# Gated DeltaNet trunk: narrower stationary blocks in the last two levels of the block inverse, and log(beta) in the bias of an exponential

### What does this kernel compute?

```python
kb = kc * bc[..., None]                      # k times beta
lower = jnp.where(strict, jnp.einsum("nbhid,nbhjd->nbhij", kb, kc) * decay, 0.0)
a_mat = lower + jnp.eye(CHUNK)
sol = lax.linalg.triangular_solve(a_mat, rhs, left_side=True, lower=True, unit_diagonal=True)
```

### Which lines change?

Both levels take only those rows and columns of the blocks whose results are read later. In level 5 the stationary block of Y has 96 columns and that of Z has 96 rows and 32 columns, the latter in twice as many matmuls of half the moving width; in level 6 all are 64 wide. The corner of Z is now read from partitions 0 to 31. Beta enters L as log(beta + tiny), added to the bias of ScalarE's exponential, and VectorE's product has one operation per head pair instead of four. A mask that nobody read is dropped.

```diff
 def gates_act2(act):                                   # once
+            nc.scalar.activation(gate_cb[:], gate_b[:], ACT.Ln, bias=eps[:, 2:3])
...
 def gates_dve2(dve):                                   # once
+            nc.vector.tensor_tensor(gate_cb[:], gate_cb[:], gate_c[:], ALU.add)
...
-                nc.scalar.activation(L[:, h, 0], L[:, h, 0], ACT.Exp, scale=-1.0, bias=gate_c[:, 0, row])
-                last = nc.scalar.activation(L[:, h, 1:3], L[:, h, 1:3], ACT.Exp, scale=-1.0, bias=gate_c[:, 1, row])
+                nc.scalar.activation(L[:, h, 0], L[:, h, 0], ACT.Exp, scale=-1.0, bias=gate_cb[:, 0, row])
+                last = nc.scalar.activation(L[:, h, 1:3], L[:, h, 1:3], ACT.Exp, scale=-1.0, bias=gate_cb[:, 1, row])
...
-            nc.scalar.activation(ys[:, a], aux[a][:, 0:T], ACT.Copy).then_inc(gd_act[a], 1)
+            nc.scalar.activation(ys[0:n, a], aux[a][0:n, 0:T], ACT.Copy).then_inc(gd_act[a], 1)
...
-                for b in range(2):
-                    h = 2 * a + b
-                    row = bass.ds(SV * j + h, 1)
-                    nc.vector.scalar_tensor_tensor(L[:, h, 0], aux[a][:, 0:P], gate_b[:, 0, row], L[:, h, 0],
-                                                   ALU.mult, ALU.mult)
-                    last = nc.vector.scalar_tensor_tensor(L[:, h, 1:3].rearrange("p n c -> p (n c)"), aux[a][:, P:3 * P],
-                                                          gate_b[:, 1, row], L[:, h, 1:3].rearrange("p n c -> p (n c)"),
-                                                          ALU.mult, ALU.mult)
-                last.then_inc(gd_dve[a], 1)
+                heads = L[:, 2 * a:2 * a + 2].rearrange("p b n c -> p b (n c)")
+                nc.vector.tensor_tensor(heads, aux[a][:, 0:3 * P].unsqueeze(1).to_broadcast([P, 2, 3 * P]), heads,
+                                        ALU.mult).then_inc(gd_dve[a], 1)
...
-                        last = mm(aux[a][:, 64 * q:64 * q + 64], L[:, h, 2 * t], right, start=True, stop=True)
+                        last = mm(aux[a][0:96, 64 * q:64 * q + 64], L[:, h, 2 * t, 0:96], right, start=True, stop=True)
...
-                        last = mm(aux[a][:, 64 * q:64 * q + 64], L[:, h, 2 * t], XT[:, h, t, 64:P], start=True, stop=True)
+                        last = mm(aux[a][0:64, 64 * q:64 * q + 64], L[:, h, 2 * t, 0:64], XT[:, h, t, 64:P], start=True, stop=True)
...
-        def left_out(mm, a):
+        def left_out(mm, a, level):
+            n, w = (96, 32) if level == 5 else (64, 64)
             for b in range(2):
                 for t in range(TT):
-                    q = 2 * b + t
-                    last = mm(aux[a][:, T + 64 * q:T + 64 * q + 64], X[:, 2 * a + b, t], ys[:, a, 64 * q:64 * q + 64],
-                              start=True, stop=True)
+                    for r in range(64 // w):
+                        c = T + 64 * (2 * b + t) + w * r
+                        last = mm(aux[a][0:w, c:c + w], X[0:n, 2 * a + b, t, 64 * r:64 * r + w], ys[0:n, a, c - T:c - T + w],
+                                  start=True, stop=True)
```

More of the change, by code:

```diff
@@ L23 @@
 NEG = -1e30
+TINY = 1.2e-38
 HEADS0 = 8
@@ L205, in trunk @@
         triu = sb("triu", [P, P])
-        mask_fox = sb("mask_fox", [P, P])
+        gate_cb = sb("gate_cb", [P, TT, V_HEADS])
         vec = sb("vec", [P, NVEC])
@@ L461, in pool_program @@
             select(triu[:], [[1, P]], 0, -1)
-            link(pool.memset(mask_fox[:], 0.0))
-            select(mask_fox[:], [[-1, P]], 0, 1, fill=NEG)
-            for n, v in enumerate((EPS, P * EPS)):
+            for n, v in enumerate((EPS, P * EPS, TINY)):
                 link(pool.memset(eps[:, n:n + 1], v))
@@ L922, in gdn_act @@
                 act.wait_ge(gg_act, 5)
+                act.wait_ge(gg_dve, 4)
                 squares(act, 0)
@@ L960, in gdn_act @@
                 yield from upto(clock, 95 + a - 2)
-                y_copy(act, j, a, P_Y5)
+                y_copy(act, j, a, P_Y5, 96)
             for a in range(SQ):
                 yield from upto(clock, 103 + a)
-                y_copy(act, j, a, P_Y6)
+                y_copy(act, j, a, P_Y6, 64)
             for t, tk, need in ((0, 111, P_U0), (1, 119, P_V1)):
@@ L995, in lt_copy, with y_copy @@
                                  ACT.Copy).then_inc(gd_act[a], 1)
-        def y_copy(act, j, a, need):
+        def y_copy(act, j, a, need, n):
             act.wait_ge(gd_pe[a], NP * j + need)
@@ L1555, in gdn_dve @@
                     low, high = slice(64 * r, 64 * r + 32), slice(64 * r + 32, 64 * r + 64)
-                    last = nc.vector.tensor_scalar(tiles(XT, a)[low, :, high], z[low, :, 32 * r:32 * r + 32], -1.0, None,
-                                                   ALU.mult)
+                    last = nc.vector.tensor_scalar(tiles(XT, a)[low, :, high],
+                                                   z[0:32, :, 32 * r:32 * r + 32], -1.0, None, ALU.mult)
                 last.then_inc(gd_dve[a], 1)
@@ L2086, in gdn_pe @@
                 pe.wait_ge(gd_act[a], NA * j + A_Y5)
-                left_out(mm, a)
+                left_out(mm, a, 5)
             for a in range(SQ):
@@ L2098, in gdn_pe @@
                 pe.wait_ge(gd_act[a], NA * j + A_Y6)
-                left_out(mm, a)
+                left_out(mm, a, 6)
             for a in range(SQ):
@@ L2218 @@
 NARROW_TILES = (((), (), (), range(16)), ((), range(8), range(8, 12), range(12, 16)))
-N_CONST = 9
+N_CONST = 8
 N_CONST_PE = 3
```

### What does the profiler show before the change?

How to read it: one execution, slowest core, us unless ns; L and a number is a source line. 1 busy time by engine, 2 the same in 40 slices (tenths; PEclk the granted TensorE clock), 3 DMA queues, 4 the chain that set the end, 5 groups by cost and what they waited for, 6 DMA issues and landing times. The chain is left out here.

```text
span 2802.2 us, 42581 instructions
## 1 busy us (share of the span) xinstructions
PE 2738.0 (98%) x15859; PEld 2397.6 (86%) x15859; DVE 1888.2 (67%) x2464; ACT 1404.3 (50%) x2139; POOL 525.7 (19%) x475
## 2 busy tenths in 40 slices
PE   8999999999999999999999999989999999999998
PEld 6878888888888888887978879879888888888887
DVE  5899675555555557788688787885766555555545
ACT  5567554444444444564473663744444444444444
POOL 0000241121211115211020110210431212111214
PEclk9999999999999999999999999999999999999999
DMA  6554355555555555555455554563555565555543
GB/s 214 167 180 144 127 188 188 191 185 194 184 191 187 188 184 186 179 207 174 143 190 167 181 161 144 198 202 116 195 183 192 181 194 191 184 194 183 192 170 131
DMA packets 246075, 501.08 MB, mean 179 GB/s; under 512 B 10919, under 2 KB 11528, under 8 KB 244648
## 3 DMA queue, kind: packets, MB, share of 16 engines
q1 hardware_dynamic: 237504, 473.99, 51.4%
q0 software_dynamic: 5616, 24.75, 2.6%
q10 hardware_dynamic: 2808, 0.38, 0.1%
HBM read 491.64 MB, written 7.44 MB: 178 GB/s over the span
## 5 line engine op out<-in xcount | busy, mean ns | idle before, releaser
L1010 DVE TENSOR_TENSOR w_lo<-raw,w_hi 128x1024 fp32r<-128x1024 f32 (+1 forms) x912 | 1147.0, 1292 | 665.1 <-ACT w_hi L576 663.5
L576 ACT ACTIVATE w_hi<-raw 128x1024 fp32r<-128x1024 f32 (+1 forms) x912 | 907.2, 1037 | 917.2 <-PE acc L1886 907.8
L1893 PE MATMUL acc<-xs,w_hi 128*128 128x512 f32 x5120 | 1276.9, 397 | 30.9 <-DVE ut L1016 15.6
L1893 PEld LDWEIGHTS acc<-xs,w_hi 128*128 128x128 f32 x5120 | 937.5, 190 | 221.4 <-issue 21.0
L1886 PEld LDWEIGHTS acc<-xs,w_lo 128*128 128x128 f32 x5120 | 665.1, 191 | 38.7 <-DVE w_lo L1010 9.9
L1886 PE MATMUL acc<-xs,w_lo 128*128 128x256 f32 x5120 | 684.3, 283 | 6.1 <-DVE w_lo L1010 6.0
L1893 PE MATMUL acc<-hs,w_hi 128*128 128x512 f32 x1920 | 465.8, 391 | 1.6 <-ACT w_hi L576 1.6
L1893 PEld LDWEIGHTS acc<-hs,w_hi 128*128 128x128 f32 x1920 | 350.3, 188 | 68.0 <-ACT w_hi L576 1.8
L583 ACT ACTIVATE tmp<-acc 128x256 f32<-128x256 f32 x448 | 169.0, 382 | 276.2 <-PE acc L1886 217.0
L1886 PEld LDWEIGHTS acc<-hs,w_lo 128*128 128x128 f32 x1920 | 251.4, 191 | 12.6
L1886 PE MATMUL acc<-hs,w_lo 128*128 128x256 f32 x1920 | 255.3, 283 | 0.0
(11 more groups left out here) (303 smaller groups left out, 1529.8 us busy)
## 6 DMA issues: line engine op xcount, KB each, us to landing
raw<-in_w_in SPq DMA_DIRECT2D x136, 1024.0 KB, 5.2
raw<-in_w_gate SPq DMA_DIRECT2D x88, 1024.0 KB, 5.2
raw<-in_w_up SPq DMA_DIRECT2D x88, 1024.0 KB, 5.1
raw<-in_w_down SPq DMA_DIRECT2D x64, 1024.0 KB, 5.0
raw<-in_w_out SPq DMA_DIRECT2D x48, 1024.0 KB, 5.1
raw<-in_w_down SPq DMA_DIRECT2D x32, 768.0 KB, 4.3
L<-g_rows POOLq DMA_DIRECT2D x4, 1536.0 KB, 9.5
I<-g_rows POOLq DMA_DIRECT2D x4, 1536.0 KB, 6.7
```

What stands on the lines that cost most here:

```text
L576: nc.scalar.activation(w_hi[:, c % 2, k], raw[:, c, k], ACT.Copy).then_inc(hi_ready, 2 if kc == 1 else 1)
L1010: nc.vector.tensor_tensor(w_lo[:, c % 2, k], raw[:, c, k], w_hi[:, c % 2, k].bitcast(F32), ALU.subtract).then_inc(lo_ready, 2 if kc == 1 e ...
L1893: mm(acc[:, m, :], w_hi[:, c % 2, k, cols], r[:, kk], start=kk == 0, stop=end, skip_group_check=True)
```

### What were the times without the change?

| | |
|---|---|
| median of three runs | 2803.24 us (2801.25 to 2803.93) |
| profiled execution, its time / its span | 2803.98 us / 2802.2 us |
| TensorE (PE) busy | 2738.0 us, 98% of the span, 15859 instructions |
| weight loads (PEld) busy | 2397.6 us, 86% |
| VectorE / ScalarE / GpSimd busy | 1888.2 / 1404.3 / 525.7 us |
| mean granted TensorE clock | 0.992 of full speed |
| stream matmuls of the low half, L1886, 256 moving columns | 684.3 us for 5120, 283 ns mean of one |
| DMA engines | 51.4% of their time in the weight queue |

### What did the forecast say?

TensorE was taken to set the time where the levels run. Savings of 16 us in the levels' matmuls and 1 us from VectorE's product gave 2786 us, range 2779 to 2797.

### Did it help?

New time over old: 0.9922, so faster.

The changed kernel takes 2781.41 us (median of six runs, 2776.92 to 2783.91) against 2803.05 us for the kernel before, timed beside it in six runs. The ratio is 0.9922, with a 95% interval of 0.991 to 0.9935: faster by 0.8%, some 22 us. Timed a second time on another occasion, it gave 2782.62 us against 2804.95, ratio 0.9921.

What follows compares the result with a forecast made beforehand.

Steps and rivals of the forecast that it cites:

- The main cause: In the inverse's last two levels TensorE is always busy, weight loads set its pace, and savings reach the end: 16 us.
- The price of a column: TensorE's weight loads in the levels: 0.86 ns a column, so 27 ns less at 96 columns, 55 at 64, 82 at 32.
- Level 5's Y: TensorE's 128 matmul instructions with 96 stationary columns: 27 ns saved on each, 3.4 us in all.
- Level 6's Y and Z: TensorE's 256 matmul instructions with 64 stationary columns: from 118 to about 72 ns each, saving 11.8 us.
- The term that was mis-sized: level 5's Z: TensorE's matmuls with 32 moving columns: from 128 at 118 ns to 256 at about 55, saving 1 us.
- The second term that was mis-sized: VectorE: VectorE's product for L, ahead of the levels: 26.2 to 15.2 us, saving 11 us, of which 1 us counted.
- The way to a slower end: Narrower TensorE loads stop overlapping the matmul ahead, adding some 22 us: 2825 us; slower by over 0.2% had chance 0.04.

### Why was the prediction right, and which of its terms were not?

**The main cause, as predicted.** The change is faster by 22 us (2803.05 to 2781.41), and the larger part is TensorE's narrower weight loads. The prediction said that in the inverse's last two levels TensorE is never idle, that the load of the stationary block sets its pace, and that time saved there comes off the end. The first two held. The third held for the larger part: the levels' matmul instructions went from 60.6 to 39.8 us, 20.8 less, and the kernel with the narrow blocks alone took 2790.55 us against 2805.69, 15 less. The smaller part is VectorE's relief by log of beta: alone it took 2796.84 us, 9 less. With level 5's Z loading 128 columns again, at the same 32 moving columns, those 256 instructions took 29.5 us in place of 9.6 and the kernel 2813.28 us.

**The price of a column.** From loads of 128 and 32 columns the prediction took 0.86 ns a column. The paces after give 0.81 at 32 moving columns ((115 − 37.5) / 96, for 128 and 32 stationary columns) and 0.79 at 64 ((118.4 − 93) / 32, for 128 and 96). The Trainium skill, "TensorE: Matmul & The Clock Gate", section "LDWEIGHTS (loading the stationary operand)", gives a load its number of columns over 1.2 in nanoseconds, whatever the rows. That is 0.83 ns a column, and the measured slopes agree. The whole does not: for 128 columns the formula gives 107 ns, while one such instruction followed another every 118, and the measurement decides. The rows made no difference here either: the two groups with 64 stationary columns took 9.2 and 9.1 us per 128 instructions, with 128 and with 64 rows.

**Level 5's Y** was to save 3.4 us and saved 3.3. **Level 6's Y and Z** were to go to about 72 ns and save 11.8 us; they went to 71 and saved 12.0 (30.3 to 18.3, taking half of Z's group for level 6). The number was right and its reason only in part. The prediction took 72 ns as the floor that 64 moving columns set. With level 6's Z made in halves of 32 stationary columns that pace was 62 ns, so the load of 64 columns still counted for 9 of the 71, and the close hit is partly luck.

**The term that was mis-sized: level 5's Z.** The prediction put a floor of 50 to 60 ns under matmuls of 32 moving columns, so that twice as many of them would save only 1 us. They followed one another every 37.5 ns and saved 5.5 us (15.1 to 9.6). The floor had been guessed from the 134 ns of the weight stream's matmuls at 256 moving columns. That row is no measure of the moving side: each of those matmuls also has a load of 128 columns, and the loads were busy nearly as long (665.1 us) as the matmuls (684.3 us).

```profile
L1886 PEld LDWEIGHTS acc<-xs,w_lo 128*128 128x128 f32 x5120 | 665.1, 191 | 38.7 <-DVE w_lo L1010 9.9
```

Whether 37.5 ns is the floor at 32 moving columns or still the load of 32 columns is not shown.

**The second term that was mis-sized: VectorE.** The prediction saw VectorE's product for L, the matrix from which the inverse is built, go from 26.2 to 15.2 us, 11 less, and let 1 us of that reach the end. Both numbers were off. Those times add up the full durations of operations that overlap: one head pair took 1.30 us before and 0.87 after, 6.9 us over 16 pairs, and the engine's busy time fell by 5.9. But more of it reached the end than was allowed: log of beta alone, with the levels as before, took 2796.84 us against 2805.69, and TensorE's idle time fell by 7.0 us at an unchanged busy time. VectorE runs behind at several places of each set of heads, and in the first set four of TensorE's waits, up to 27 us after the products, went away with it. How much of this half is the number of operations and how much the dropped factor stays open: four plain products in place of one cost 1.5 us, within the spread of the runs. They brought back a wait of 0.20 us right behind the products, where it had been 0.43 before, and none of those 20 us later.

**Why the total still came out near 2786.** The two terms were low by 4.5 and about 5 us, which would have put the time near 2776. The profiled run, the fastest, did take 2776.92 us. The others took 2778.57 to 2783.91. In the profile of the repeated timing the rest of TensorE's work was 2682.0 us against 2677.4 before, and in those of three variants with narrow blocks in both levels (beta as a factor again, four plain products, level 6's Z in halves) it was 2683.5, 2684.3 and 2681.4. With the levels as before and only log of beta it was 2677.1. In the repeated timing a stretch at 250 to 275 us was granted a clock of 0.93 in place of 1.00. That does not explain all of it, since with four products that stretch had 1.00 and the rest took 2684.3 us. Whether the narrow blocks bring the longer rest about or it is chance was not tested. So a total only 5 us off is in part luck: two terms that were too small met a loss that the prediction did not have.

**The way to a slower end** was that loads of less than the full array no longer overlap the matmul ahead. They did overlap: with 96 stationary columns a load lasts 165 ns and a matmul 246, and one such instruction followed another every 93 ns. The prediction's prices without overlap were 170, 145 and 92 ns; measured were 93, 71 and 37.5.

### What carries over to other kernels?

Where a matmul has few moving columns, look at its weight loads first: busy time over count on the load side, next to the same on the matmul side. That the two are near each other is not enough: at 32 stationary and 64 moving columns they were 57 and 62 ns, with the moving columns as the limit, and the loads had 2.0 us of idle time before them beside 14.5 busy. If the two are equal and the loads have almost no idle time (1.0 us beside 30.8 in Z's group before), every stationary column whose result nobody reads costs time, even when trimming it means more instructions: 256 matmuls of 32 by 32 took 9.6 us where 128 of 128 by 64 had taken 15.1. And price an engine's relief by starts and not by durations, then look for the other engines' waits further on, since the backlog it leaves was felt 20 us later here.

### What did the runs show of the hardware that was not expected?

The pace of a float32 matmul instruction here (a matmul of the program is two of them), by stationary and moving columns: 128 by 64, 118 ns; 96 by 64, 93; 64 by 64, 71; 32 by 64, 62; 32 by 32, 37.5; 128 by 32, 115.

The granted clock can fall while TensorE is shown busy without a gap. In the kernel whose level 5 moved 32 columns behind each load of 128, it was 0.83 of full speed on average over 20 us of the second set (its two levels are 2.4 and 1.2 GHz), and eight of the stream's matmuls of 512 moving columns took 3.65 us there where eight took 2.0 some 13 us earlier. Just before the slow ones, 32 of the instructions of 128 by 32 columns had run, at some 115 ns each. The changed kernel, with the same 32 moving columns behind loads of 32, was granted 1.00 over the same levels. Over the ten runs the mean clock was 0.986 to 0.990, against 0.993 to 0.995 for the changed kernel.

On VectorE a product with a per-partition factor as third operand (0.34 and 0.47 us for 128 and 256 elements, one operand in PSUM) is dearer by 60 ns each than the plain product of the same size (0.28 and 0.41).
